# The sum of the rotary parts, from GpSimd to VectorE

## What was changed

VectorE forms the sum of the rotated parts itself, directly after the sine product of the same chunk and ahead of the cosine product of the next. GpSimd keeps the loads of the weights and the key copies. Buffers, their number and all semaphores stay as they are.

```diff
@@ vector
+        def add(n, i):
+            k = chain(n, i)
+            e.wait_ge(s_ta, k + 1)
+            e.wait_ge(s_tb, k + 1)
+            if k >= NCH:
+                e.wait_ge(s_o16, k - NCH + 1)
+            e.tensor_tensor(out=tc[k % NCH][:], in0=ta[k % NCH][:], in1=tb[k % NCH][:], op=ALU.add).then_inc(s_tc, 1)
+
...
             if after_chunk:
                 rotate_sin(n, GROUPS[g - 1][2])
+                add(n, GROUPS[g - 1][2])
             if kind == "qk":
                 rotate_cos(n, g, i)
@@ gpsimd
-        def add(k):
-            cs = k % NCH
-            e.wait_ge(s_ta, k + 1)
-            e.wait_ge(s_tb, k + 1)
-            if k >= NCH:
-                e.wait_ge(s_o16, k - NCH + 1)
-            e.tensor_tensor(out=tc[cs][:], in0=ta[cs][:], in1=tb[cs][:], op=ALU.add).then_inc(s_tc, 1)
-
...
         for k in range(NTB * NQK):
-            add(k)
 
             i = k % NQK
             for x in range(k - 4, k + 1) if i == NQK - 1 else (k - 4,):
```

## What the kernel has to compute

```python
def rope(t, pos):
    ...
    t1, t2 = tf[..., :half], tf[..., half:]
    return jnp.concatenate([t1 * cos - t2 * sin, t2 * cos + t1 * sin], axis=-1).astype(t.dtype)

def reference(...):
    ...
        hdn = rmsnorm(x, norm_gain[i])
        proj = jnp.einsum("bsd,de->bse", hdn, w_in[i])
        q_a, k_a, v_a, g_a, q_b, k_b, v_b, g_b = jnp.split(proj, split_at, axis=-1)
        q_a = rope(rmsnorm(q_a.reshape(b, S, A_HEADS, HEAD_DIM), q_norm_a[i]), pos)
        k_a = rope(rmsnorm(k_a.reshape(b, S, A_KV_HEADS, HEAD_DIM), k_norm_a[i]), pos)
        ...
        o_a, _, _ = banded_attention(q_a, k_a, v_a, A_WINDOW - 1, sinks=sinks_a[i])
        o_b = dilated_attention(q_b, k_b, v_b)
        ...
        x = x + jnp.einsum("bse,ed->bsd", mixed, w_out[i])
```

## Baseline

| | |
|---|---|
| time, median of 3 runs | 997.54 us (989.53 to 998.58) |
| the profiled execution's own time | 989.29 us |
| span of its slowest core, core 2 | 987.7 us |
| spans of the eight cores | 961.0 to 987.7 us |
| busy on core 2: PE | 803.3 us (81%) |
| busy on core 2: DVE | 646.2 us (65%) |
| busy on core 2: ACT | 632.3 us (64%) |
| busy on core 2: POOL | 360.2 us (36%) |
| mean granted TensorE clock, core 2 | 0.928 of full speed |

### Profiler output for the unedited kernel

One profiled execution on the slowest core, in us unless ns is written; L12 is line 12 of the kernel. 1 busy time (PEld: TensorE's weight loads), 2 busy tenths in 40 slices (PEclk: granted clock), 3 DMA queues, 4 the chain that ended last, 5 costly groups with the idle time before them and its releaser, 6 DMA issues.

```text
span 987.7 us, 23444 instructions; the slowest of 8 cores (961.0 to 987.7 us)
## 1 busy us (share of the span) xinstructions
PE 803.3 (81%) x7405; PEld 433.6 (44%) x7456; DVE 646.2 (65%) x782; ACT 632.3 (64%) x950; POOL 360.2 (36%) x266
## 2 busy tenths in 40 slices
PE   1976798999999999999975677776667877797997
PEld 1432343443433444344443455554455655542443
DVE  2662394876949587694936478887667887832333
ACT  3762676677677667766769777888997988700000
POOL 3551164473635547373724442233441111200000
PEclk9987899999999999999989687888898989998999
DMA  9999575382634537147168896543777658079997
GB/s 178 164 203 163 119 129 138 90 176 61 159 112 118 152 92 170 44 91 178 56 182 218 176 230 164 134 132 89 194 197 190 168 148 203 3 216 303 301 308 235
DMA packets 188583, 157.64 MB, mean 160 GB/s; under 512 B 121008, under 2 KB 165040, under 8 KB 187952
## 3 DMA queue, kind: packets, MB, share of 16 engines
q1 hardware_dynamic: 156224, 116.24, 49.7%
q0 software_dynamic: 16208, 13.11, 8.4%
q10 hardware_dynamic: 16032, 26.78, 8.2%
HBM read 109.42 MB, written 48.23 MB: 160 GB/s over the span
## 4 chain that ended last, share of the span: by engine, by line
PE 41%; issue 15%; ACT 14%; DMA 14%; DVE 10%; POOL 3%; ACTq 1%; SPq 1%; DVEq 1%; POOLq 0%
PE pj_ps L252 18%; ACT Pb L830 6%; PE st_ps L1050 5%; PE ol_ps L1050 5%; DMA w<-w_in 4%; DMA MTs<-Mx 4%; PE ol_ps L765 4%; PE pj_ps L272 3%; DMA GTs<-g 3%; DVE tot L886 2%; PE st_ps L704 2%; PE rot_ps L264 2%; DVE tb L419 2%; ACT junk L308 2%; DVE Pb L866 2%
## 5 line engine op out<-in xcount | busy, mean ns | idle before, releaser
L252 PE MATMUL pj_ps<-xsT,w 128*128 128x512 bf16 x1314 | 312.4, 390 | 14.1 <-DVE vst L434 8.6
L830 ACT ACTIVATE Pb<-st_ps 128x1024 bf16<-128x1024 f32 (+1 forms) x236 | 226.4, 1012 | 38.8 <-PE st_ps L704 37.6
L481 POOL TENSOR_TENSOR tc<-ta,tb 128x512 f32<-128x512 f32 x104 | 136.7, 1317 | 215.2 <-DVE tb L419 215.2
L765 PE MATMUL ol_ps<-Pb,V 128*64 128x128 bf16 (+1 forms) x1616 | 155.0, 253 | 66.8 <-DVE M L896 38.0
L252 PEld LDWEIGHTS pj_ps<-xsT,w 128*128 128x128 bf16 x1344 | 130.9, 100 | 175.5 <-issue 32.5
L411 DVE SCALAR_TENSOR_TENSOR ta<-pj_ps,gv,cosb 128x512 f32<-128x512 f32 x104 | 77.0, 741 | 116.5 <-ACT qc L329 116.2
L765 PE MATMUL ol_ps<-Pb,ones_sb 128*64 128x128 bf16 (+1 forms) x1616 | 151.8, 249 | 0.0
L765 PEld LDWEIGHTS ol_ps<-Pb,V 128*64 128x64 bf16 x1616 | 97.9, 120 | 108.5 <-issue 103.0
L866 DVE TENSOR_TENSOR Pb<-Pb,mask_b 128x1024 bf16<-128x1024 bf16 (+1 forms) x172 | 115.8, 693 | 40.3 <-ACT Pb L830 39.7
L426 DVE TENSOR_TENSOR o<-tc,rinv 128x512 bf16<-128x512 f32 x104 | 132.8, 1289 | 5.7 <-DMA QTs<-o 5.7
L704 PE MATMUL st_ps<-Qc,Kc 64*128 64x128 bf16 (+1 forms) x1616 | 108.4, 252 | 34.5 <-ACT Pb L830 30.1
(11 more groups left out here) (51 smaller groups left out, 884.0 us busy)
## 6 DMA issues: line engine op xcount, KB each, us to landing
x<-x SPq DMA_DIRECT2D x128, 128.0 KB, 4.8
out<-acc ACTq DMA_DIRECT2D x128, 128.0 KB, 4.3
xt<-x SPq DMA_DIRECT2D x120, 128.0 KB, 4.0
QTs<-o SPq DMA_DIRECT2D x64, 128.0 KB, 3.9
GTs<-g ACTq DMA_DIRECT2D x64, 128.0 KB, 3.7
Qc<-QTs SPq DMA_DIRECT2D x16, 512.0 KB, 7.4
Gc<-GTs SPq DMA_DIRECT2D x16, 512.0 KB, 5.8
w<-w_in POOLq DMA_DIRECT2D x13, 512.0 KB, 27.1
```

What stands on the lines that cost most here:

```text
L252: i = e.matmul(pj(g)[:], lhsT=w16[:, dc, col:col + 128], rhs=xsT[n % 2][:, dc, :], start=(dc == 0), stop=(dc == 7))
L481: e.tensor_tensor(out=tc[cs][:], in0=ta[cs][:], in1=tb[cs][:], op=ALU.add).then_inc(s_tc, 1)
L765: i = e.matmul(at(ol[p, t, :]), lhsT=ones_sb[:] if t else v[h], rhs=pb[:, h, col:col + width], start=begin, stop=J.last and col + width == ...
L830: e.activation(out=Pb[k % NP][:, :, J.col0:], in_=st_ps[k % 2][:, :, J.col0:], func=AF.Exp).then_inc(s_exp, 1)
```

## Expected

The prediction took TensorE to set the pace in the projection, with VectorE's load about the same; 2 to 4 us off the waits and the stage's last chunks made 997.5 less 2.5, 995 us, range 983 to 1005.

## Timing with the edit

The edit cost 2.4% of the run time.

The change made the kernel slower: 1015.34 us (median of 4 runs, 1012.33 to 1021.41) against 994.46 us for the kernel before in the same comparison, a ratio of 1.0239 with a 95% interval of 1.0201 to 1.0277. The profiled execution took 1012.33 us, with spans of 991.1 to 1010.7 us on the eight cores.

What follows compares the result with a forecast made beforehand.

Steps and rivals of the forecast that it cites:

- A wash per chunk: On VectorE, a sum of 0.70 to 0.77 us is offset by the normalisation losing about 0.76 us of stretch.
- Scaling x: On VectorE, 1.78 us on the mean, 1.28 us where GpSimd rests; may give back some 10 us in all.
- TensorE sets the pace: Projection stage: matmuls idle only 12.6 us in 450, rotation matmul waits 11.8 us; little more than 20 us winnable.
- The way to the other side: 40 key copies stretch sums by 0.8 us, delaying cosine products; half a microsecond on 40 to 60 chunks, about 1020 us; slower 0.18.

Runs made afterwards that it cites:

- the late sum: Against the changed kernel, each chunk's sum moved behind the next chunk's cosine product, without the wait for the product just ahead; 991.38 us, ratio 0.9989 to before.

## Looking back

### Why the prediction was wrong

The forecast was 995 us, no change; the kernel took 1015.34 us against 994.46 us. The main cause is VectorE's load while the query and key chunks of a block pass: from a block's first cosine product to the value copy behind its last sine product it took 44.33 us after the change and 40.04 us before, and TensorE, which waits for VectorE to read its PSUM banks, stood still for most of the difference: between the first and the last block's gates it was idle for 55.9 us after and 34.3 us before. That added work suffices was shown on the kernel before: forming each sine product twice, with the sums left on GpSimd, lengthened the stretch by 6.05 us and the kernel to 1027.55 us.

**"A wash per chunk": the step that failed.** The prediction set a sum of 0.70 to 0.77 us, in which it reckoned a wait for the sine product just ahead, against 0.76 us won back by the normalisation that GpSimd's sums had stretched. Both were mis-sized, and the stretching of the sums by GpSimd's key copies, which the prediction named, got no price in its sum.

- The sum cost more. It lasts 0.938 us on the mean, 0.86 us less its overlap of 0.08 us, and ahead of it VectorE loses 0.25 us waiting for its own sine product: 1.11 us, 14.4 us for the 13 chunks of a block. No row had shown the price of that wait; without any key copy the sum would still have cost 0.86 us.
- The normalisation gave back less. The 1.44 us that the prediction read in a timeline stood for a normalisation beside a GpSimd sum, but the mean of all was 1.289 us and fell to 0.678 us, 0.61 us and not 0.76 us. And only 10 of 13 normalisations of a block lie in the stretch that TensorE waits for; the last 3 come behind it, where TensorE has gates to do. That is 5.9 us a block.
- Scaling x gave back 2.0 us a block, as the prediction said in kind (it said some 10 us in all; 28 scalings became 0.46 us shorter, 13 us). Waits of VectorE for others fell by 2.2 us.
- 14.4 - 5.9 - 2.0 - 2.2 = 4.3 us a block, which is close to the measured 4.29 us.

**The two extra costs of the sum, each removed.** Summing one chunk later, in the same place, so that no sum waits for the product ahead of it, brought the kernel to 1002.04 us. Cutting the key copies to 16 of 512 columns, with place and wait kept, brought it to 995.44 us: the sums fell from 0.938 to 0.692 us. Removing both brought 970.74 us with the sum behind the next cosine product, and 972.09 us (one execution) with it ahead of that product.

**"TensorE sets the pace."** As a bound on the gain this held: the prediction allowed little more than 20 us, and the best order, with the key copies cut to 16 columns, gained 2.1% (970.74 us against 993.0 us). But it did not ask how much room VectorE had, and where it counts there was little: 37.1 us of work in the 40.0 us of the stretch. Its 65% over the span and its long idle time between blocks said nothing about that.

**The way to the other side.** The prediction named it: key copies stretch the sums, and the sum delays the cosine product, for 1020 us. The direction and nearly the size were right, the account only in part, so that the closeness of the number is partly luck. A copy cost 0.64 us of sum on the mean (0.245 us on each of 104 sums, 40 copies), and the wait of VectorE for itself is missing from it. The delay by place did not show as a cause of its own: with short copies the kernels with the sum ahead of the cosine product and behind it came to the gates of the last block within 1 us of each other (471.4 and 472.4 us, one execution each).

**What the collision is.** VectorE's operations with two inputs from SBUF (the sum, the normalisation, scaling x) change their duration with GpSimd's work; those with one input from PSUM (the products and the value copies) stay at 0.67 to 0.75 us throughout. The Trainium skill, page "GPSIMD Engine Reference", section "Key points", says that GpSimd shares its SBUF interfaces with VectorE, with contention where a VectorE instruction has two SBUF inputs. The trace agrees. In the kernel before, the sums on GpSimd hit the normalisations; in the kernel after, the key copies hit the sums, and never the normalisations, whose longest took 0.692 us on the eight cores: a copy starts when a normalisation ends, and the next sum mostly comes two instructions later.

### What to carry to other kernels

Judge an engine's spare time in the stretch in which another engine depends on it, not over the span: here an engine busy 65% of the time was busy 37 us in 40. When work moves between engines, price each instruction at its place, with the wait for the instruction just ahead of it on the same engine and with what runs beside it; the same sum one instruction later, behind the next cosine product, cost 24 us less (991.38 us against 1015.34 us). When a move removes one collision, look for the next work that starts at that point.

### What the runs showed of the hardware

- A VectorE instruction that waits for the one just ahead of it on VectorE starts 0.25 us later than one that does not: 0.85 us after the start of the sine product against 0.60 us. With one instruction in between (the last sum of a block, where the value copy stood between it and its sine product) a sum started 0.60 us after that instruction, so the loss was gone.
- A sum that started within a key copy ended with it: the copy of 2.37 us at 256.37 us ended at 258.74 us, the sum at 258.68 us; with the late sum, 252.70 and 252.66 us. The later it started, the shorter it seemed (1.73 and 1.38 us). On the eight cores 242 of the 244 sums that started within a copy ended 0.04 to 0.09 us before the copy's recorded end. The Trainium skill, page "SBUF — State Buffer", section "SBUF: two separate sides", calls the shared ports an exclusive lock under which the second instruction waits for the whole of the first. The trace agrees that the sum is held up, but it then ends with the copy, not its own 0.69 us behind it. Whether the sum starts ahead of the copy's recorded end, or that end is recorded late, was not tried.
- A sum of 128x512 float32 that waited for the instruction ahead of it and met no key copy took 691 to 694 ns; one that did not wait took 680 ns on the mean. The Trainium skill, page "VectorE: DVE Perf Modes", in the section on the TRN2 errata, has 691 ns for this size; the trace agrees for the sum that waits.
